# A second running product for the inverse decay, and the gram rows moved ahead of the last masks, in a state-chain loop

### Which function is being tuned?

```python
decay = jnp.exp(-jnp.exp(wlog))
def step(S, inp):
    r_t, w_t, k_t, v_t, a_t, b_t = inp
    sa = jnp.einsum('bhvk,bhk->bhv', S, a_t)
    S = S * w_t[:, :, None, :] + sa[..., None] * b_t[:, :, None, :] + v_t[..., None] * k_t[:, :, None, :]
    y = jnp.einsum('bhvk,bhk->bhv', S, r_t)
    return S, y
...
S, y = wkv7_scan(S0.astype(f32), rh, heads(decay), kh, vh, -kk, kk * ah)
```

### What does the change do?

The reciprocal of the running product was taken on VectorE in two halves, one after the state update of turn 2 and one before that of turn 3. Now ScalarE computes the growth `GROW`, the inverse of each decay, by one more `Exp` in turn 1, and VectorE makes `PIN` by a second scan over it in turn 3, with restarts from the constant tile `CEIL`. GpSimd copies the last 16 columns of the first half of `AR` into `RT`, and the last chunk's product reads that copy, so that `ar_used` is signalled one turn earlier. The instructions that make `AR` move from behind the loop to the end of turn 3, ahead of the two masks of turn 4.

```diff
@@ TensorE, early_products
                     if c:
-                        w = C if c < CHUNKS - 1 else TAILP
-                        mm = heads(lambda r: y(r, w), lambda r: SS[r, :], lambda r: AR[m][r, 0, C * c:C * c + w], start=False)
-                        if c == CHUNKS - 1:
+                        if c < CHUNKS - 1:
+                            mm = heads(y, lambda r: SS[r, :], lambda r: AR[m][r, 0, C * c:C * c + C], start=False)
+                        else:
+                            heads(lambda r: y(r, TAILP), lambda r: SS[r, :], lambda r: RT[m][r, :], start=False)
+                        if c == CHUNKS - 2:
                             mm.then_inc(ar_used, 1)
@@ ScalarE, iteration
                     if operands and s_ == 1:
                         act.wait_ge(z_left, n + 1)
+                        if later(n):
+                            act.wait_ge(pinv_made, n)
+                        activation(GROW, DEC[:, 0:TOK], ACT.Exp, scale=-0.5 * DECAY_SCALE, bias=-decay_bias).then_inc(growth_ready, 1)
                         activation(DEC[:, 0:TOK], DEC[:, 0:TOK], ACT.Exp, scale=0.5 * DECAY_SCALE, bias=decay_bias)\
                             .then_inc(gates_ready, 1)
@@ VectorE, iteration
-                def inverses(lo, hi):
-                    return nc.vector.reciprocal(PIN[:, lo:hi], PPT[:, lo:hi])
+                def inverses():
+                    vec.wait_ge(growth_ready, n + 1)
+                    link(nc.vector.tensor_tensor_scan(PIN[:, T], CEIL, GROW, 1.0, ALU.min, ALU.mult))
+                    vec.sem_inc(pinv_made, 1)
...
+                def gram_rows():
+
+                    if chain:
+                        vec.wait_ge(ar_used, j + 1)
+                    tt(AR[m][:, 1, 1:TOK], NKK[:, 1:TOK], PPT[:, 0:TOK - 1], ALU.mult)
+                    link(tt(AR[m][:, 0, T], r_all[:, n, :], PPT[:, T], ALU.mult))
+                    for z, d in zip(starts(AR[m][:, 1, :]), starts(NKK)):
+                        ins = copy(z, d)
+                    ins.then_inc(ar_ready, 1)
...
                     if operands and s_ == 3:
-                        inverses(TOK // 2, TOK)
+                        inverses()
...
-                    if operands and s_ == 2:
-                        inverses(0, TOK // 2)
                     if operands and s_ == 3:
                         rows()
+                        gram_rows()
                 if operands:
-                    if chain:
-                        vec.wait_ge(ar_used, j + 1)
-                    tt(AR[m][:, 1, 1:TOK], NKK[:, 1:TOK], PPT[:, 0:TOK - 1], ALU.mult)
-                    link(tt(AR[m][:, 0, T], r_all[:, n, :], PPT[:, T], ALU.mult))
-                    for z, d in zip(starts(AR[m][:, 1, :]), starts(NKK)):
-                        ins = copy(z, d)
-                    ins.then_inc(ar_ready, 1)
                     vec.wait_ge(kr_ready, n + 1)
@@ GpSimd, iteration
+                    nc.gpsimd.tensor_copy(RT[par_], AR[par_][:, 0, TAIL:PROMPT])
                     nc.gpsimd.tensor_copy(AT[par_][:, 0:TAILP], AR[par_][:, 1, TAIL:PROMPT]).then_inc(at_ready, 1)
```

More of the change, by code:

```diff
@@ L62 @@
 LN_SCALE = 65536.0
-RSTEPS = 5
+RSTEPS = 6
 DECAY_SCALE = -float(np.exp(-0.5))
@@ L253, in build @@
     AT = [sb(f"a_tail{i}", [128, C], at=at_hh) for i in range(2)]
+    RT = [sb(f"r_tail{i}", [128, TAILP], at=at_hh) for i in range(2)]
     scrap = sb("scrap", [128, 8], at=at_hh)
@@ L266, in build @@
     L2 = [sb(f"l2_{i}", [128, 4 * 128], at=at_h) for i in range(2)]
+    GROW, CEIL = sb("growth", [128, TOK], at=at_h), sb("ceiling", [128, TOK], at=at_h)
     SAX, VX = sb("sax", [128, 9, C], at=at_mix), sb("vx", [128, 9, C], at=at_mix)
@@ L313, in build @@
         y_mm s_mm sp_ready s_ready y_ready sax_ready vx_ready fin_mm fin_ready mean_mm centered ycsq_ready gram_b_mm
-        sout_ready stk_ready trans_bk_mm var_mm var_ready gnroot scaled affine out_ready wkv_stored kkmax_ready z_left ta_ready kr_ready pool_gate act_gate summed""".split()
+        sout_ready stk_ready trans_bk_mm var_mm var_ready gnroot scaled affine out_ready wkv_stored kkmax_ready z_left ta_ready kr_ready pool_gate act_gate summed growth_ready pinv_made""".split()
     (lora_mm, gate_mm, kksum_mm, bonus_mm, trans_mm, gram_mm, gates_ready, kp_ready, kksq_ready, kkroot,
@@ L319, in build @@
      sout_ready, stk_ready, trans_bk_mm, var_mm, var_ready, gnroot, scaled, affine, out_ready, wkv_stored,
-     kkmax_ready, z_left, ta_ready, kr_ready, pool_gate, act_gate, summed) = [sem(n) for n in RSEMS]
+     kkmax_ready, z_left, ta_ready, kr_ready, pool_gate, act_gate, summed, growth_ready, pinv_made) = [sem(n) for n in RSEMS]
     xset_ready = [sem(f"xset_ready{z}") for z in range(2)]
@@ L1683, in _ @@
             pool_link(nc.gpsimd.memset(ZD, 0.0))
-            for z in (ZD[:, 0:PROMPT:C], ZD[:, PROMPT:TOK:TSAMPLE]):
-                nc.gpsimd.memset(z, 1.0)
+            pool_link(nc.gpsimd.memset(CEIL, 3e38))
+            for b in (ZD, CEIL):
+                for z in (b[:, 0:PROMPT:C], b[:, PROMPT:TOK:TSAMPLE]):
+                    nc.gpsimd.memset(z, 1.0)
             pool.wait_ge(unit_used, end("v"))
```

### What did one profiled run look like?

One profiled execution on the slowest core, in us unless ns is written; L12 is line 12 of the kernel. 1 busy time (PEld: TensorE's weight loads), 2 busy tenths in 40 slices (PEclk: granted clock), 3 DMA queues, 4 the chain that ended last, 5 costly groups with the idle time before them and its releaser, 6 DMA issues.

```text
span 2704.6 us, 67797 instructions
## 1 busy us (share of the span) xinstructions
PE 2606.8 (96%) x25416; PEld 2515.6 (93%) x25416; DVE 1617.6 (60%) x2707; ACT 1307.9 (48%) x2014; POOL 468.4 (17%) x798
## 2 busy tenths in 40 slices
PE   6899999999999789999899999999999999999997
PEld 4899999999999789999788888799999999999997
DVE  7766546664566597533565656446666466655664
ACT  3666334443344355433456666535665344433442
POOL 1322002220022210000012222222221022200222
PEclk8999999999999989999999999899999999999999
DMA  5544544444444444445101011154455445555544
GB/s 177 168 156 155 163 161 157 159 159 157 162 155 139 175 143 155 156 157 164 58 31 40 27 40 35 70 182 161 156 163 169 163 162 166 164 168 163 163 145 143
DMA packets 113617, 377.57 MB, mean 140 GB/s; under 512 B 11984, under 2 KB 22864, under 8 KB 113104
## 3 DMA queue, kind: packets, MB, share of 16 engines
q1 hardware_dynamic: 113488, 375.67, 42.5%
HBM read 363.02 MB, written 12.60 MB: 139 GB/s over the span
## 4 chain that ended last, share of the span: by engine, by line
PE 91%; DVE 6%; ACT 1%; issue 1%; DMA 0%; DVEq 0%; POOL 0%; SPq 0%; POOLq 0%; ACTq 0%
PE bank L584 26%; PE bank L582 26%; PE bank L583 26%; PE bank L690 12%; DVE win L373 1%; DVE pinv L1373 0%; DMA pext<-pool_st 0%; PE bank L838 0%; PE bank L847 0%; DVE h_lo L1283 0%; PE bank L908 0%; DVE wlo L1235 0%; DVE x L1485 0%; PE bank L909 0%; DVE ar L1417 0%
## 5 line engine op out<-in xcount | busy, mean ns | idle before, releaser
L1235 DVE TENSOR_TENSOR wlo<-raw,whi 128x1024 fp32r<-128x1024 f32 (+1 forms) x672 | 801.6, 1197 | 652.1 <-ACT whi L937 631.1
L937 ACT ACTIVATE whi<-raw 128x1024 fp32r<-128x1024 f32 (+1 forms) x672 | 689.9, 1033 | 813.7 <-PE bank L584 804.2
L582 PE MATMUL bank<-h_hi,whi 128*128 128x304 f32 (+1 forms) x3264 | 975.2, 299 | 31.9 <-DVE h_lo L1260 20.0
L584 PE MATMUL bank<-h_hi,wlo 128*128 128x304 f32 (+1 forms) x3264 | 976.7, 299 | 0.0
L583 PE MATMUL bank<-h_lo,whi 128*128 128x304 f32 (+1 forms) x3264 | 974.7, 299 | 0.0
L582 PEld LDWEIGHTS bank<-h_hi,whi 128*128 128x128 f32 x3264 | 618.5, 189 | 34.3 <-issue 23.7
L584 PEld LDWEIGHTS bank<-h_hi,wlo 128*128 128x128 f32 x3264 | 618.9, 190 | 0.0
L583 PEld LDWEIGHTS bank<-h_lo,whi 128*128 128x128 f32 x3264 | 618.6, 190 | 0.1
L582 PE MATMUL bank<-act_hi,whi 128*128 128x304 f32 (+1 forms) x1376 | 410.2, 298 | 0.9 <-DVE act_lo L1342 0.9
L584 PE MATMUL bank<-act_hi,wlo 128*128 128x304 f32 (+1 forms) x1376 | 409.8, 298 | 0.0
L583 PE MATMUL bank<-act_lo,whi 128*128 128x304 f32 (+1 forms) x1376 | 407.4, 296 | 0.0
(11 more groups left out here) (230 smaller groups left out, 3310.1 us busy)
## 6 DMA issues: line engine op xcount, KB each, us to landing
raw<-W_all SPq DMA_DIRECT2D x640, 512.0 KB, 3.4
raw<-W_all SPq DMA_DIRECT2D x32, 192.0 KB, 3.1
wkv_out<-sout SPq DMA_DIRECT2D x16, 288.0 KB, 2.1
pool_weights<-W_all SPq DMA_DIRECT2D x2, 2048.0 KB, 12.6
l<-L_all SPq DMA_DIRECT2D x16, 256.0 KB, 2.8
s<-wkv_st SPq DMA_DIRECT2D x16, 256.0 KB, 2.8
x<-xT SPq DMA_DIRECT2D x4, 608.0 KB, 6.1
x_spill<-x SPq DMA_DIRECT2D x1, 2432.0 KB, 7.2
```

The lines of the kernel that those rows point to most:

```text
L582: mm_(acc, wh, xh, start=first, stop=False)
L584: return mm_(acc, wl, xh, start=False, stop=last)
L937: activation(WHI[q][:, 0:n], RAW[q][:, 0:n], ACT.Copy).then_inc(whi_ready, 1)
L1235: tt(WLO[q][:, 0:n], RAW[q][:, 0:n], WHI[q][:, 0:n].bitcast(f32), ALU.subtract).then_inc(wlo_ready, 1)
```

### How fast was the old version?

| | before |
|---|---|
| time, median of 3 | 2708.68 us (2707.93 to 2709.07) |
| the profiled execution | 2706.36 us, span 2704.6 us |
| PE busy | 2606.8 us (96%) |
| DVE (VectorE) busy | 1617.6 us (60%) |
| ACT (ScalarE) busy | 1307.9 us (48%) |
| POOL (GpSimd) busy | 468.4 us (17%) |
| chain that ended last | PE 91%, DVE 6%, ACT 1%, issue 1% |

### Did it help?

About level: a run takes 0.25% more time than it did.

The changed kernel takes 2714.06 us (median of 18 runs, 2709.67 to 2717.69) against 2707.89 us for the kernel before, measured beside it (18 runs, 2702.03 to 2709.07). The ratio is 1.0025, with a 95% interval of [1.0018, 1.0032]: slower by about 0.2 to 0.3%. The profiled execution took 2714.06 us, its span 2712.3 us.

The account below looks back on a forecast made before the run. TensorE, nearly always busy, loses time at each iteration's end waiting for VectorE, whose stretch there is the path. About +4.5 us over 15 iterations, less some 1 us in the first two: +3.5 us, 2712.2 us; range 2705 to 2717.

Parts of the forecast that it names:

- The main cost is the new order: End of each iteration: last masks wait behind the gram rows, so TensorE starts the gram products 0.3 us later.
- The first reciprocal was off the path: VectorE, turn 2: removing its 1.09 us gives nearly nothing, since VectorE otherwise waits there for TensorE's products.
- The state update and the rows behind it stay where they are: VectorE, turn 3: scan with its wait takes 1.00 us, the second reciprocal held the update 1.01 us; no shift.
- A scan without its wait would give 0.3 us and no more: VectorE, per iteration: even this gives 0.3 us, short of the 0.36 us needed to be over 0.2% faster.
- The first two iterations were to give back 1 us: First two iterations, no chain on TensorE: the missing reciprocal may give back some 1 us.
- The strongest way to slower: Extra Exp delays ScalarE's output copy and VectorE; last updates cost 0.45 us each; together 0.5 us an iteration, 2716 us.

### Why was the prediction right in its direction and main mechanism, and wrong in two of its terms?

The forecast was 2712 us, 2705 to 2717, most likely within 0.2% of before; measured were 2714.06 us against 2707.89 us, ratio 1.0025, interval [1.0018, 1.0032], just above those 0.2%. The direction and the main mechanism were right; the rise was 6.2 us where the sum had 3.5 us.

- **The main cost is the new order: right.** The forecast had the gram rows push the last masks back by some 1.03 us, so that TensorE loses its wait for the gram rows, gains one for the masks, and starts the gram products 0.3 us later, since two updates and a product still lie between the masks and them. The trace after has the wait (1.04 us for the last masks, none for the gram rows), and 0.63 us between the start of the first of those updates and the gram products (0.6 us was the estimate). With the new order alone, the reciprocals put back, an iteration took 26.44 us in the place of 26.12 us, and the kernel took 1.0033 times as long [1.0022, 1.0044]. That is the main cause of the outcome, 0.31 of the 0.48 us that the change costs per iteration (0.34 us when the order is changed with the scan already in): the order moved a TensorE input (the last masks) behind work that TensorE needs later.

- **The first reciprocal was off the path: right.** VectorE spends that time idle instead, 0.38 and 0.51 us before the two masks of turn 3, ended both times by TensorE. The second of these masks began 1.46 us after the state update of turn 2 before (1516.22 to 1517.68) and 1.47 us after it now (1520.93 to 1522.40).

- **"The state update and the rows behind it stay where they are": the term that was set at nothing and was not.** The forecast set a scan and its wait, 1.00 us, equal to the second reciprocal, 1.01 us. The scan behind the new wait took 1.09 us until the state update began, and that update no longer overlapped with what came before it: from the start of the scan to the start of the row behind the update it is 1.30 us, against 1.12 us with a reciprocal (1517.89 to 1519.01 in the trace before). With the gram rows put back and only the scan kept, an iteration took 26.26 us, 0.14 us more than before. Together with the new order it is 0.17 us (26.44 to 26.61 us). The Trainium skill, "VectorE: DVE Perf Modes", section "The DRAIN you can't avoid", reports that eight copies in a row took as long with a semaphore after each as with one after the last, so that the semaphore cost nothing extra; the section adds that a next instruction starts earlier where it is not held back. In the runs here the wait did cost: moving the one wait to where the result is read brought the 1.30 us down to 0.87 us, with the state update starting 0.08 us before the scan had ended, and an iteration from 26.61 to 26.20 us.

- **A scan without its wait would give 0.3 us and no more: right.** On VectorE's path it gives 0.25 us over the reciprocal (1.12 to 0.87 us). Of that an iteration in the old order got only 0.08 us (26.12 to 26.05 us), because VectorE then waits for TensorE's products before the last mask. With the wait moved and the new order kept, the kernel is level with the kernel before (0.9996 [0.9987, 1.0005]): the quicker scan and the dearer order nearly cancel.

- **The first two iterations were to give back 1 us: a third of it came.** The first, where TensorE waits 3.93 us (3.31 us after) for VectorE's rows, got 0.61 us shorter, from its first product `tb,ones` to its gram products (9.34 us before, 1307.81 to 1317.15; 8.73 us after, 1308.71 to 1317.44). The second got 0.27 us longer (23.55 to 23.82 us). And the third lost some 1.2 us more than the others (1.70 - 0.48 us), which the forecast did not have. An estimate puts that down to TensorE's clock: this iteration took 24.10 to 24.25 us in the four kernels whose clock stood at 1.00 there, and 25.77 and 25.81 us in the two where it fell (mean 0.66 and 0.68 of full speed from 1340 to 1345 us).

- **The strongest way to slower did not come.** The forecast saw 0.5 us an iteration if the extra `Exp` on ScalarE delays VectorE and the last updates cost their full 0.45 us each. The iteration did get 0.48 us longer, but from the order and from the scan's wait: the last updates and the product between them took 0.63 us together, and with the `Exp` and the small copy on GpSimd in, the old order kept and the wait moved, an iteration was 0.08 us shorter than before. ScalarE's output copy comes later, and VectorE's row `o_lo` behind it now waits 1.16 us in the place of 0.73 us, but the mask after that begins 1.92 us after the state update before it (1516.82 to 1518.74), where it was 1.91 us before (1512.11 to 1514.02), since VectorE then waited 0.43 us for TensorE at that place. The copy takes 0.20 us of an engine that waits 19.9 us in every iteration. Neither was run by itself.

The sum by the traces, from the first `tb,ones` to the sixteenth and last gram products: -0.61 + 0.27 + 1.70 + 13 x 0.48 us gives 7.6 us. The spans differ by 7.7 us: the chain began 0.90 us later, and what follows it gave back about as much. The forecast had 3.5 us of it; it lacked about 2.4 us for the scan and its wait (14 x 0.17 us), 1.2 us in the third iteration and 0.7 us in the first two.

### What carries over to other kernels?

Before work is moved ahead on one engine, look at what its consumer's list asks for first: gram rows that are ready early bring nothing when the masks behind them are needed earlier on TensorE. When an instruction is replaced by a quicker one, compare the start of what follows, not the durations, and put the wait for its result where the result is read; here that was worth 0.41 us of 26.6 us per iteration in the new order and 0.22 us in the old one, where the exchange of instruction with the wait right behind it cost 0.14 to 0.17 us. And when a path gets shorter, ask what holds the loop next: of 0.25 us gained on VectorE's path, the old order kept 0.08 us, because TensorE's products came next.

### What did the runs show of the hardware that was not expected?

- A wait right behind a VectorE instruction cost more than the idle time shown beside it (0.31 us): moving it to the reader made the path from the scan to the second row behind it 0.43 us shorter (1.30 to 0.87 us). Of the difference, 0.08 us are an overlap that came back: the next instruction began 0.08 us before the scan had ended.
- TensorE's clock fell to half for a part of the window of 1340 to 1345 us (mean granted clock 0.68 and 0.66) in two kernels, the change and the one with the order alone and reciprocals. Just before, in the second iteration, TensorE had waited 1.30 and 1.06 us for the last masks. The wait by itself does not explain it: the new order with the scan's wait moved waited 1.02 us at the same place and kept 1.00, and so did waits of 1.04 us in every later iteration of the change. In the three kernels with the old order the clock also stayed at 1.00 there. What made the difference is not shown. The row of that wait of 1.02 us:

```profile
1340.03 0.68 PE L692 MATMUL bank<-inv,t 64*64 64x64 f32 x16 [1.02 <-DVE t L1403]
```
